# A hybrid decoder layer on one core: new instruction order in the RWKV-7 recurrence, small LRU outputs gathered and turned on TensorE

**Trace summary.** The page is one execution under the profiler, slowest core; times in us unless marked ns, Lnnn a source line. Parts: engine busy times, 40 slices in busy tenths (PEclk is TensorE's granted clock), DMA queues, the critical chain, the costliest instruction groups (busy, mean ns, idle before and its releaser), DMA issues. The chain is left out here.

```text
span 4517.7 us, 77377 instructions
## 1 busy us (share of the span) xinstructions
PE 4011.3 (89%) x30129; PEld 2458.7 (54%) x30129; DVE 1649.5 (37%) x3181; ACT 1228.9 (27%) x2251; POOL 542.5 (12%) x801
## 2 busy tenths in 40 slices
PE   5999888997759999689885899999699999999799
PEld 3555444544436666455554777777355555555444
DVE  3003233304546666456664666665111111111010
ACT  3002212203325445355553444444100000000000
POOL 0000111000001111255541111111000000000000
PEclk9999999999979999889997999999799999999899
DMA  3121444321231221211111111101411011010133
GB/s 92 57 77 57 72 72 77 47 98 54 60 94 37 50 52 30 55 39 48 43 42 43 36 38 39 38 23 30 143 31 30 14 30 30 24 30 24 65 111 100
DMA packets 305248, 240.95 MB, mean 53 GB/s; under 512 B 90054, under 2 KB 275132, under 8 KB 296252
## 3 DMA queue, kind: packets, MB, share of 16 engines
q1 hardware_dynamic: 288460, 197.75, 15.3%
q0 software_dynamic: 14192, 38.95, 4.9%
q10 hardware_dynamic: 2304, 0.26, 0.0%
HBM read 155.41 MB, written 81.48 MB: 52 GB/s over the span
## 5 line engine op out<-in xcount | busy, mean ns | idle before, releaser
L316 PE MATMUL z_acc<-hT,z_wt 128*128 128x424 f32 (+1 forms) x2320 | 826.4, 519 | 5.5 <-DMA z_wt<-in_w_in 5.5
L2429 PE MATMUL m_gp<-hT,m_wg 128*128 128x424 f32 (+1 forms) x1920 | 702.5, 519 | 34.6 <-DMA m_wg<-in_w_oa 34.6
L316 PEld LDWEIGHTS z_acc<-hT,z_wt 128*128 128x128 f32 x2320 | 442.1, 191 | 388.7 <-issue 388.7
L2429 PEld LDWEIGHTS m_gp<-hT,m_wg 128*128 128x128 f32 x1920 | 365.7, 191 | 351.7 <-issue 351.7
L2435 PE MATMUL m_op<-m_o,m_wg 128*128 128x424 f32 (+1 forms) x960 | 359.9, 518 | 0.0
L2447 ACT ACTIVATE m_sg<-m_gp 128x424 f32<-128x424 f32 (+1 forms) x120 | 62.7, 523 | 993.6 <-PE m_gp L2429 993.6
L944 PE MATMUL a_S<-a_kh,a_qb 96*128 96x512 f32 (+3 forms) x640 | 284.5, 540 | 23.5 <-DMA a_kh<-kT 14.8
L1271 PE MATMUL s_kn<-s_wuk,s_ckT 128*128 128x512 f32 x528 | 293.5, 638 | 7.6 <-ACT s_sq L1349 5.0
L2435 PEld LDWEIGHTS m_op<-m_o,m_wg 128*128 128x128 f32 x960 | 182.4, 190 | 157.9 <-issue 157.9
L2460 DVE SCALAR_TENSOR_TENSOR m_sg<-m_sg,m_op 128x424 f32<-128x424 f32 (+1 forms) x80 | 47.6, 595 | 587.4 <-PE m_op L2435 587.4
L2514 PE MATMUL y_acc<-y_wo,y_mb 128*128 128x512 f32 (+1 forms) x544 | 236.7, 598 | 23.1 <-DMA y_mb<-mT 23.1
(11 more groups left out here) (367 smaller groups left out, 5778.1 us busy)
## 6 DMA issues: line engine op xcount, KB each, us to landing
zT<-z_xm SPq DMA_DIRECT2D x17, 1056.0 KB, 4.0
s_ck<-in_cache_ckv SPq DMA_DIRECT2D x256, 64.0 KB, 1.8
z_wt<-in_w_in SPq DMA_DIRECT2D x29, 512.0 KB, 4.1
zT<-z_st SPq DMA_DIRECT2D x12, 1056.5 KB, 6.2
r_xs<-zT SPq DMA_DIRECT2D x48, 256.0 KB, 3.2
m_wg<-in_w_in SPq DMA_DIRECT2D x24, 512.0 KB, 4.0
mT<-m_macc POOLq DMA_DIRECT2D x8, 1056.0 KB, 5.5
n_xin<-in_x_prompt SPq DMA_DIRECT2D x16, 512.0 KB, 3.2
```

Source lines behind the costliest of these rows:

```text
L316: last = nc.tensor.matmul(acc[c][:, 0:tn], wt[:, u, k], hT[:, k, t0:t0 + tn], start=(k == 0), stop=(k == KD - 1))
L2429: last = nc.tensor.matmul(gp[i % 2][:, 0:tn], wg[:, k, q], hT[:, q, t0:t0 + tn], start=(q == 0), stop=(q == KD - 1))
```

**Starting point.**

- median of 3 runs: 4508.64 us (4508.45 to 4511.54)
- profiled execution: 4519.22 us, its span 4517.7 us
- TensorE busy: 4011.3 us, 89% of the span
- VectorE, ScalarE, GpSimd busy: 37%, 27%, 12%
- mean granted clock of TensorE: 0.949 of full
- projection, first to last matmul: 87.4 to 1000.7 us
- recurrence, first matmul to last gate: 2438.4 to 3196.4 us

**Task.**

```python
h = rms_norm(x, p['norm_g'])
z = h @ p['w_in']                       # 1024 -> 7200 columns
a_c, conv_new = causal_conv(a_x, conv_buf, conv_w, conv_b)      # width 4, 512 channels
a_y, lru_h = rg_lru(a_c, lru_h0, ...)   # gates, then h = a*h + u along the tokens
o_a = a_y * silu(a_g)
b_y, rw_S = rwkv7_mix(b_s, rw_prev, rw_S0, p)                   # 8 heads of 64
o_b = b_y * silu(b_g)
o_c = attend(q, ckv, c_pe) * silu(c_g)
merged = g_a * (o_a @ w_oa) + g_b * (o_b @ w_ob) + g_c * (o_c @ w_oc)
y = x + merged @ w_out

# rwkv7_mix, one token of one head
sa = S @ kk_t
S = S * w_t - outer(sa, b_t) + outer(v_t, k_t)
o_t = S @ r_t
```

**Modification.** In the projection the six small stores leave `lru_store`. VectorE copies their values into a tile `keep`, 36 columns per unit, within parts 0 and 3. At the phase's end TensorE turns `keep` in two transposes (two units each), VectorE copies the result to `later.lruT`, and SyncE stores it in 16 DMAs of rows of 128 values. POOL issues the next unit's load right after the `oaT` store and looks for that store's landing behind the load. The landing of all 25 late outputs is awaited at the end of `prep_phase` instead of the program's end.

In the recurrence the order within a frame changes on TensorE, ScalarE and VectorE. `carry` is gone as a step; its matmuls are issued one by one between those of `solve`. `bonus` comes before `input_scales` in the `r1` chain (and so the waits on it are renumbered, and `bon` has four buffers). The diff, cut to its core:

```diff
                 def lru_load(n):
...
-                    g.wait_ge(in_now, n * loaded.per + loaded.per)
-                    g.sem_inc(loaded.sem, loaded.per)
+                def lru_loaded(n):
+                    g.wait_ge(in_now, n * loaded.per + loaded.per)
+                    g.sem_inc(loaded.sem, loaded.per)
+                def lru_last_stored(n):
+                    g.wait_ge(out_now, n * l_stored.per)
+                    g.sem_inc(l_stored.sem, l_stored.per)
                 def lru_store(n):
-                    g.wait_ge(*h_r.now(n))
-                    apart(g, idle_g)
-                    g.dma_start(O["p_lru_h"]..., hv[:, T - 1:T])
...
-                    g.wait_ge(out_now, n * l_stored.per + l_stored.per)
-                    g.sem_inc(l_stored.sem, l_stored.per)
+                lru_load(0); lru_loaded(0); lru_store(0)
+                with g.Fori(1, 4) as n:
                     lru_load(n)
+                    lru_last_stored(n)
+                    lru_loaded(n)
                     lru_store(n)
+                lru_last_stored(4)
 # SyncE, end of the projection, behind the nine DMAs of s_shift
+                sp.wait_ge(sh_cp, 2)
+                for n in range(4):
+                    src = later.lruT[n % 2 * LRU_OUT:(n % 2 + 1) * LRU_OUT, n // 2]
+                    for dst, k0, k1 in ((p_lru_h, 0, 1), (s_lru_h, 1, 9), (p_lru_conv, 9, 12), (s_lru_conv, 12, 36)):
+                        sp.dma_start(dst, src[k0:k1]).then_inc(later.outs, 16)
 # VectorE, part 0 and part 3
+                        nc.vector.tensor_copy(kept[:, 9:12], xa[:, T:T + 3])
+                        nc.vector.tensor_copy(kept[:, 12:36]..., xb[:, :, TS:TS + 3])
+                        nc.vector.tensor_copy(kept[:, 0:1], hv[:, T - 1:T])
+                        nc.vector.tensor_copy(kept[:, 1:9], sv(hv)[:, :, TS - 1])
 # TensorE, recurrence
-                def solve(n):
+                def solve(a, n):
...
+                    for i, (b, c, e) in enumerate(pairs):
+                        if a is not None:
+                            last = mm(bank[2 + b // 2][HALF[c], ...], Xt[HALF[1 - c], b, e], AH[HALF[1 - c], b, e]...)
+                        if n is not None:
+                            k, h = i // 2, i % 2
+                            last = mm(ob[HALF[h], ...], St[HALF[h], n % 2, k], QT[HALF[h], ...], start=False, ...)
 # frame of TensorE
                     y(3)
+                    if a is not None:
+                        tokens(a, xs[:, a % 2, 2], VT)
                     on(c, link, 5)
                     x(3)
-                    if a is not None:
-                        tokens(a, xs[:, a % 2, 2], VT)
+                    on(i, bonus)
                     on(c, link, 6)
                     y(4)
                     on(i, input_scales)
-                    on(o, output_scales)
...
                     x(5)
-                    on(c, carry)
+                    on(o, output_scales)
                     on(c, final_states)
-                    on(a, solve)
+                    solve(a, c)
                     on(i, grams, 0)
-                    on(i, bonus)
 # frame of ScalarE
                     on(i, rate)
+                    on(i, key_scale)
                     on(i, exponentials)
...
                     on(o, centred)
-                    on(i, key_scale)
+                    on(a, tokens_a)
                     level(a, 3)
                     on(i, input_roots)
                     on(o, output_roots)
-                    on(a, tokens_a)
+                    on(a, tokens_v)
                     level(a, 4)
-                    on(a, tokens_v)
...
-                    on(c, outputs)
                     on(c, final_states)
                     on(a, solved)
+                    on(c, outputs)
 # frame of VectorE (keys is split in keys and weighed_keys, removal in removal_keys and removal)
                     on(c, link, 3)
-                    level(a, 2)
+                    on(i, keys)
+                    level_x(a, 2)
+                    level_xt(a, 2)
                     on(c, link, 4)
-                    on(i, keys)
+                    on(i, weighed_keys)
                     on(c, link, 5)
...
                     inverses(i, o)
+                    on(i, bonus)
                     on(c, link, 7)
+                    level_x(a, 4)
+                    on(i, removal_keys)
+                    level_xt(a, 4)
                     on(i, removal)
-                    level(a, 4)
+                    level_xt(a, 5)
                     on(o, output)
-                    level(a, 5)
-                    on(o, gate)
                     on(a, solved)
                     on(i, grams, 0)
-                    on(i, bonus)
                     on(a, tail)
                     on(i, grams, 1)
+                    on(o, gate)
                     on(i, first_level)
```

More of the change, by code:

```diff
@@ L333, in _ @@
                 nc.tensor.transpose(gate[0][0:64, P:2 * P], sh[:, 5:9].rearrange("p i n -> p (i n)"), ident[:]).then_inc(sh_pe, 1)
+                pe.wait_ge(*o_r.now(3))
+                for h in range(2):
+                    last = nc.tensor.transpose(gate[1][0:2 * LRU_OUT, h * P:(h + 1) * P], keep[:, 2 * h:2 * h + 2].rearrange("p a k -> p (a k)"), ident[:])
+                last.then_inc(sh_pe, 1)
             def copy_out(eng, op, chunks, lru, mix, last_tokens=None):
@@ L519, in _ @@
                 nc.vector.tensor_copy(later.shT[0:64, 1], gate[0][0:64, P:2 * P]).then_inc(sh_cp, 1)
+                v.wait_ge(sh_pe, 2)
+                nc.vector.tensor_copy(later.lruT[0:2 * LRU_OUT].rearrange("p h c -> p (h c)"), gate[1][0:2 * LRU_OUT, 0:2 * P]).then_inc(sh_cp, 1)
 LAST = NB
+LATE_OUTS = 9 + 16
 def skewed(eng, stages):
@@ L1729, in clear_pads @@
                         if n == 16:
-                            after(g, r1_pe.now(n - 1, 5))
+                            after(g, r1_pe.now(n - 1, 4))
                             g.memset(lw[:], 0.0)
@@ L1934, in link @@
                         last.then_inc(st_pe.sem, 1)
-                def carry(n):
-                    after(pe, qt_r.now(n))
-                    for k in range(NCH):
-                        for e in range(2):
-                            last = mm(ob[HALF[e], k * C:(k + 1) * C], St[HALF[e], n % 2, k], QT[HALF[e], k * C:(k + 1) * C], start=False, stop=True, skip_group_check=True)
-                    last.then_inc(o_pe.sem, 1)
                 def final_states(n):
@@ L1959, in lora_w @@
                     else:
-                        after(pe, bon_r.now(n - 1))
+                        after(pe, kk_r.now(n - 1))
                     mm(r1[:], lora[0:64, place(n)[0]], wa[0:64, columns(n)], start=True, stop=True).then_inc(r1_pe.sem, 1)
@@ L1974, in input_scales @@
                 def input_scales(n):
-                    after(pe, rt_r.now(n))
+                    after(pe, bon_r.now(n))
                     after(pe, rb_r.now(n))
@@ L1981, in bonus @@
                 def bonus(n):
-                    after(pe, kk_r.now(n))
+                    after(pe, rt_r.now(n))
                     after(pe, rkk_r.now(n))
@@ L2314, in inverses, with removal_keys @@
                         nc.vector.reciprocal(gi8[:], go8[:]).then_inc(grc_r.sem, 1)
+                def removal_keys(n):
+                    after(v, r1_pe.now(n, 5))
+                    stt(out=kk[:], in0=xs[:, n % 2, 1], scalar=par(KK, place(n)[0]), in1=r1[:], op0=ALU.mult, op1=ALU.mult).then_inc(kk_r.sem, 1)
                 def removal(n):
-                    pair = place(n)[0]
-                    after(v, r1_pe.now(n, 4))
-                    stt(out=kk[:], in0=xs[:, n % 2, 1], scalar=par(KK, pair), in1=r1[:], op0=ALU.mult, op1=ALU.mult).then_inc(kk_r.sem, 1)
                     after(v, kk_r.now(n))
@@ L2328, in bonus @@
                 def bonus(n):
-                    after(v, r1_pe.now(n))
-                    tt(bon[:, n % 3], r1[:], xs[:, n % 2, 2], ALU.mult).then_inc(bon_r.sem, 1)
+                    after(v, r1_pe.now(n, 4))
+                    tt(bon[:, n % 4], r1[:], xs[:, n % 2, 2], ALU.mult).then_inc(bon_r.sem, 1)
                 def output(n):
@@ L2338, in output @@
                     after(v, bon_r.now(n))
-                    stt(out=oT[:, n % 2], in0=oT[:, n % 2], scalar=par(GNG, pair), in1=bon[:, n % 3], op0=ALU.mult, op1=ALU.add).then_inc(t2_r.sem, 1)
+                    stt(out=oT[:, n % 2], in0=oT[:, n % 2], scalar=par(GNG, pair), in1=bon[:, n % 4], op0=ALU.mult, op1=ALU.add).then_inc(t2_r.sem, 1)
                 def gate(n):
@@ L2353, in frame @@
                     on(c, link, 1)
-                    level(a, 1)
+                    level_x(a, 1)
+                    level_xt(a, 1)
                     on(c, link, 2)
```

72 lines of the change are left out of this document (43 added, 29 removed).

**Predicted.** TensorE, busy 89% of the span, was taken as the bound, paying where it idles or runs at lower clock. Projection stall -53, tail +8 and recurrence -61 sum to -106: 4413 from the profiled execution, 4403 us from the median; range 4370 to 4450.

**Outcome.** The kernel now needs 1.8% less time.

The changed kernel takes **4426.93 us** (median of 4 runs, 4426.32 to 4427.99) against 4508.55 (4507.70 to 4511.54) for the kernel before on the same chip: a ratio of 0.9822, with a 95% interval of 0.9808 to 0.9837. That is 81.6 us less. Forecast were 4403, in a range of 4370 to 4450: the sign was right and the range held the time, but the gain was 24 us smaller than the sum said. The profiled executions differ by more than the medians: span 4517.7 before, 4426.5 after, 91.2 us.

What follows compares the result with a forecast made beforehand.

Steps and rivals of the forecast that it cites:

- Projection, the stall: Projection units 1 to 3: six small stores delay the next load; removing them ends TensorE's waits before the gates, -53 us.
- Projection, the tail: Projection's end: 16 output DMAs on SyncE after the last matmul, uncovered, at 0.5 us each, +8 us.
- Recurrence, the walk: Recurrence full frame in the new order: 36.35 us falls to 33.6 at full clock; the whole stage -61 us.
- The three waits that were to go: Recurrence frame: TensorE's waits at `tokens_v` (1.00), x(3) (0.70) and y(5) (1.06) vanish, 2.8 us a frame.
- the four called added: Recurrence frame: new waits at the last Xt (0.3), `input_scales` (0.5), x(5) (0.2) and `solved` (0.3), together 1.3 us.
- The overlap of carry and solve: Recurrence frame: carry interleaved with solve saves 0.8 us, bounds 0 and 0.99.
- Recurrence, the clock: Recurrence: with no wait over 0.5 us left, TensorE runs at full clock; the mean frame was 0.9 us above the full-clock one.
- rival C: Recurrence: `input_scales` waits behind the bonus product, lower clock for half of each frame; slower, 4523 us, 3%.
- From the profiled execution to the median: Whole kernel: -106 from the profiled execution's 4519.22 gives 4413; 10.6 more off to the median gives 4403.
- A: Projection: something other than the small stores, namely zT, holds the load; only +8 comes in, 4456 us, 6%.
- B: Recurrence: waits only move, VectorE and ScalarE chains set the frame; saves 15 of 61, 4449 us, 12%.
- D: Recurrence: the new order overlaps more than allowed, frame at 32 us; 4379 us, 12%.

Runs made afterwards that it cites:

- e3: Changed kernel with the next unit's load issued again behind the wait for the unit's big oaT store; 4422.94 us.
- e2: Changed recurrence with the projection of the kernel before; 4459.24 us.
- e11: Kernel before, with four identity matmuls filling each of two TensorE waits (ahead of `tokens_v` and y(5)) in units below 16; 4497.81 us.
- e1: Changed projection with the recurrence of the kernel before; 4461.72 us.
- e4: Changed kernel with the 25 late output DMAs issued by SyncE at the start of the next phase; 4415.76 us.
- e10: Changed kernel with the old order in every unit: `input_scales` before the bonus product, bonus product behind the first grams; 4427.53 us.
- e8: Changed kernel with the carry in one piece ahead of the solve instead of interleaved with it; 4430.82 us.
- e7: Changed kernel with the old order of bonus product and scales in units 17 to 19 alone; 4429.88 us.
- e9: Changed kernel with the 25 late outputs issued in the next phase and three identity matmuls in each of four sample-frame waits; 4411.36 us.
- e6: Changed kernel with five or six identity matmuls filling each of four TensorE waits in the sample frames (units 16 and up); 4421.72 us.

**Why the prediction was right, and where it missed.**

**Projection, the stall: right** in cause and size. The load followed the store within a microsecond, and the stage lost 53.0 us, 53 forecast from counting matmuls. The six small stores were the cause (e3). The step was too generous in one point: the profiled execution it was counted in had longer stalls than others (904.2 and 902.5 us in e2 and e11 instead of 913.3). The median gained 45 us in e1, where the traces of before and after differ by 53.0 - 5.1 = 48 in this part.

**Projection, the tail: right, priced too high.** +5.1 instead of +8: the 16 issues took 0.31 us apiece, not 0.5. I had taken the price from the row of 8 transfers of 6.5 KB (0.55 each), but the new ones of 1 to 24 rows went out faster. The rule of the Trainium skill (DMA: Bandwidth & Descriptors, Issuing engines are not separate DMA queues), that issue time is usually small beside the transfer, would have given 0 to 2; the runs disagree with it here, as 25 issues moved out of the barrier brought 6.5 us (e4).

**Recurrence, the walk: the frame right, one term of its sum wrong.** A full-clock frame was walked at 33.5 and measured 33.5; the sum of stalls gave 34.05, and 33.6 was taken. The three waits that were to go are gone. Of the four called added, `solve` has 0.24 (0.3 forecast), `tail_inner` 0.56 (0.3), and x(5) some 0.1 (0.2). The fourth, 0.5 before `input_scales`, is the step that was wrong: it adds nothing. The 0.43 us that stand there are for GpSimd's copy of the reciprocals and not for the bonus product, and they were in the full-clock frame of before already (2846.80 above); with the old order they stay as well (e10). Without this term the sum is 33.55. The overlap of carry and solve had about the right size: 0.8 was taken, and 0.60 (against e8) to 0.83 (against the earlier trace rows) measured. The 0.4 by which e8's frame is longer is this less the wait for Xt, which the forecast had as a term of its own.

**Recurrence, the clock: here the sum failed.** It said "with no wait over 0.5 us left I expect full clock". For the full frames this was nearly so: 33.96 in the mean, 0.5 above the full-clock frame where before it was 1.1; I had added only 0.1. Three of the 14 frames (35 us, at 0.95) make up 0.3 of the 0.5. In the sample frames it was wrong, and these I hadn't walked at all. I gave them "only the overlap, 4 us" because they have no level 3 to 5. But that is what makes them different: the chains of i and o are the same as in a full frame, while TensorE has fewer matmuls to cover them with (687 against 911 in the frame of unit 18). Waits of 0.7 to 0.8 stood there before the change too, two of them; the new order made them four, with 3.5 us in the frame instead of 2.1, and the clock went to 0.77. -4 was forecast and +9.2 seen (about +6 over several executions). This is rival C's mechanism, short new waits that put TensorE at its lower clock, but in 4 frames and not in 15. The place named, `input_scales` behind the bonus product, is one of the three where a wait was added, and taking the swap back won nothing (e7).

That the clock is the larger part is shown in two ways. The same frames with the same instructions took 31.4 and 31.5 us at 1.00 in e2, against 35.7 and 37.6 at 0.81 and 0.77. And filled waits went with 1.00 and frames of 31.5 (e9), while the same remedy made the old kernel 10.4 us faster (e11), with an interval that leaves out 1. What isn't explained is when it falls: e2 had no fewer waits, unfilled, and kept 1.00.

With signs against the forecast, the recurrence's miss is +13 in the samples, +4 in the full frames (-51 with the first one, for -55) and +2 in the starting and filling frames (the starting one rose by 1.6, as the bonus is now on its chain; with the old chain, in e10, it is back at 23.5): 19 of 19.

**From the profiled execution to the median.** I subtracted 106 from a span, and then 10.6 more for its distance from the median, as if an execution that far above its median would stay there. But what put it there was most likely longer stalls and lost clock (913.3 us of projection against 904.2 and 902.5 in other executions, full frames of 37.46 against 37.14 in e1), and these are just what the change removes. The spans differ by 91.2, the medians by 81.6. So the 24 us between 4403 and 4427 are: recurrence +19, tail -3, the other phases -1, this step +9.

**Rivals.** A (4456): refuted by e3. B (4449, waits only moved): no; the frames gained 3.5 of 3.65. D (4379): no. C: as said, in the samples alone. What stays open: why the same program's clock falls in one sample frame and not in another (143.1 to 151.7 in five executions), and which of the five waits of a sample frame matters most. Only one swap was tried by itself (e7), which took out the wait before `tail_inner` and shortened that before `input_scales`, and the clock stayed low.

**What to carry to other kernels.**

When an order of instructions is rewritten for the full frames of a loop, walk the thin frames (the last, the partial ones) as well: they have the same chains with less work to cover them, and here the clock lost there cost up to 6 us in one frame where the added waits cost 1.15. When waits are counted, look at frames at full clock: a wait can be hidden in the others. Where TensorE's waits can't be closed, a few matmuls on data that nobody reads, about as long as the wait, are worth trying. Stores of many 4-byte elements should be off any queue that a load waits for, and small output DMAs out of the last stretch before a barrier; and a gain counted in one profiled execution should be measured against several.

**What the runs showed of the hardware.**

**A VectorE instruction that got faster because its neighbour moved.** The two products of `weighed_keys` take 1.86 us before and 0.74 after, with the same shapes. Groups by line, of before and then of after:

```profile
L2302 DVE SCALAR_TENSOR_TENSOR r_lw<-r_xs,r_prm,r_kf 128x512 f32<-128x512 f32 x20 | 37.2, 1858 | 0.7
```

```profile
L2335 DVE SCALAR_TENSOR_TENSOR r_lw<-r_xs,r_prm,r_kf 128x512 f32<-128x512 f32 x18 | 13.4, 742 | 0.0
```

In the kernel before, GpSimd's product of `keys` started 0.04 us behind it. The timelines of VectorE and GpSimd:

```profile
2578.51 1.86 DVE L2302 SCALAR_TENSOR_TENSOR r_lw<-r_xs,r_prm,r_kf 128x512 f32<-128x512 f32 x1
2578.55 1.27 POOL L1757 TENSOR_TENSOR r_BK<-r_kf,r_enc 128x512 f32<-128x512 f32 x1 [7.86 <-DVE r_kf L2299]
```

In the changed kernel they are apart in 19 of 20 frames (GpSimd's from 2761.26 for 1.27 us, VectorE's at 2764.03), and VectorE's takes 0.73 to 0.74 us in each. In the one frame where they still meet, the first, it takes 1.85 again:

```profile
2398.17 1.85 DVE L2335 SCALAR_TENSOR_TENSOR r_lw<-r_xs,r_prm,r_kf 128x512 f32<-128x512 f32 x1
2398.22 1.26 POOL L1783 TENSOR_TENSOR r_BK<-r_kf,r_enc 128x512 f32<-128x512 f32 x1 [2.59 <-DVE r_kf L2330]
```

The Trainium skill (SBUF — State Buffer, SBUF: two separate sides) says that a VectorE instruction with two SBUF inputs and a GpSimd instruction that reads SBUF exclude each other for their whole length, and that the one that starts first goes through. The trace agrees with the first: the 1.12 us that went are near GpSimd's 1.27. It doesn't show the second, as VectorE's record begins 0.04 us ahead and is the one that grew. No run tried what the shorter instruction is worth in time.

**The clock at short waits.** The frame of unit 18, with five or six waits of 0.5 to 0.8 us, had a mean granted clock of 0.77 in two executions of five, 0.90 in two and 1.00 in one; the means lie between the levels of 1.2 and 2.4 GHz. With four waits of 0.2 to 0.8 us, 2.1 us in all, it had 1.00 in three of three, and with the waits filled in two of two (e6, e9). Full frames with four waits of 0.2 to 0.6 us had 1.00 in 11 of 14 (the changed kernel).

**Interleaving.** Carry and solve on different quadrants take 1.54 us together, against 2.14 (e8) and 0.99 + 1.38 (before) one behind the other: an overlap of 0.6 to 0.8 us, of which the wait for Xt takes 0.24 back.
